# Routed experts in blocks of 64 rows on two column halves of TensorE

## What was changed

A block is 64 rows. The h2 rows are stored by `route` as high and low 16-bit halves, and as two half rows of 512 columns each, so that a gather brings 128 half rows with one row of 2 KB in each partition. TensorE transposes the 16-bit halves with one f16 matmul each. `gate` and `up` share a buffer, and one matmul of 512 columns takes 256 of gate and 256 of up; its stationary operand has 64 columns, and two matmuls in turn write partitions 0 to 63 and 64 to 127 of one bank. Products of a block come after the hidden product of the next block. Each expert has at least two blocks. GpSimd walks all blocks in pairs with rows, indices and outputs doubled, and waits for the scatter before only where an expert begins. The block table is made with blocks in partitions and turned by two matmuls. `route` also splits the first expert's up weights. The core of the diff:

```diff
-BLK = 128
+BLK = 64
+HALF_D, HALF_FF = D // 2, FF // 2
...
-LAST_BLOCK = SEQ * TOPK // BLK + EXPERTS - 2
-NBMAX = LAST_BLOCK + 5
+MIN_BLOCKS = 2
+LAST_BLOCK = SEQ * TOPK // BLK + (EXPERTS - TOPK) * MIN_BLOCKS
+NBMAX = P
+assert LAST_BLOCK + 4 <= NBMAX
...
+            def rows_hi(n, par):
+                act.wait_ge(h2_ready, n + 1)
+                if not (isinstance(n, int) and n < 2):
+                    act.wait_ge(h2_out[par], 8 * (n - par))
+                act.activation(h2_split[:, par, :, 0, :], h2[:, par, :].rearrange("p (h n) -> p h n", h=2), ACT.Copy).then_inc(h2_hi, 1)
...
+            def rows_lo(n, par):
+                dve.wait_ge(h2_hi, n + 1)
+                dve.tensor_tensor(h2_split[:, par, :, 1, :], h2[:, par, :].rearrange("p (h n) -> p h n", h=2),
+                                  h2_split[:, par, :, 0, :], ALU.subtract).then_inc(h2_lo, 1)
...
-            for part in range(2):
-                weights_hi(act, keep, "gate", 0, 0, part)
+            rows_hi(NT - 1, 1)
+            for n in ("gate", "up"):
+                for part in range(2):
+                    weights_hi(act, keep, n, 0, 0, part)
...
-    step.did(dve.tensor_scalar(nb, nb, 1.0, None, ALU.max))
+    step.did(dve.tensor_scalar(nb, nb, float(MIN_BLOCKS), None, ALU.max))
...
-        slots = sb("slots", [P, NTABLE, SLOT], I32)
-        source = sb("source", [P, 1], I32)
-        target = sb("target", [P, 1], I32)
-        xe = sb("xe", [P, D])
-        xT = [sb(f"xT{s}", [P, DC, P], F16) for s in ("hi", "lo")]
-        act_g = sb("act_g", [P, FF])
-        hid = sb("hid", [P, FF])
-        hidT = [sb(f"hidT{s}", [P, FC, P], F16) for s in ("hi", "lo")]
-        y_out = sb("y_out", [P, D])
-        g_ps, h_ps = bank("g_ps"), bank("h_ps")
-        u_ps = [bank(f"u_ps{i}") for i in range(2)]
-        x_ps = [bank(f"x_ps{i}") for i in range(2)]
-        y_ps = [bank(f"ye_ps{i}") for i in range(2)]
+        slots = sb("slots", [P, NBMAX + PBLK, SLOT], I32)
+        source = [sb(f"source{i}", [P, 1], I32) for i in range(2)]
+        target = [sb(f"target{i}", [P, 1], I32) for i in range(2)]
+        xe = sb("xe", [P, 2, HALF_D])
+        ident16 = sb("ident16", [P, P], F16)
+        xT = [sb(f"xT{s}", [P, DC, BLK], F16) for s in ("hi", "lo")]
+        act_g = sb("act_g", [P, HALF_FF])
+        hid = sb("hid", [P, HALF_FF])
+        hidT = [sb(f"hidT{s}", [P, FC, BLK], F16) for s in ("hi", "lo")]
+        y_out = sb("y_out", [P, 2, HALF_D])
+        gu_ps, h_ps, y_ps = (bank(n) for n in ("gu_ps", "h_ps", "ye_ps"))
+        x_ps = [bank(f"x_ps{s}") for s in ("hi", "lo")]
+        h2_rows = io["h2"].rearrange("t (h n) -> (t h) n", h=2)
+        x1_rows = io["x1"].rearrange("t (h n) -> (t h) n", h=2)
+        lanes = [slice(h * BLK, (h + 1) * BLK) for h in range(2)]
...
+        def over_pairs(eng, first, unit, finish):
+            first()
+            pairs = (eng.value_load(tables[0:1, TOTAL_OF:TOTAL_OF + 1], min_val=EXPERTS * MIN_BLOCKS, max_val=LAST_BLOCK) + 1) // 2
+            for p in range(2):
+                unit(0, p)
+            with eng.Fori(1, pairs) as i:
+                for p in range(2):
+                    unit(i, p)
+            finish(pairs)
...
+        SPLITS = (((("gate", 0),), (("gate", 1), ("up", 0))), ((("up", 1),), (("down", 0), ("down", 1))))
...
+            def gather(p):
+                pool.indirect_dma_start(xe[:, p, :], None, h2_rows,
+                                        bass.IndirectOffsetOnAxis(ap=source[p][:, 0:1], axis=0)).then_inc(xe_in, 16)
+            def scatter(p):
+                pool.indirect_dma_start(x1_rows, bass.IndirectOffsetOnAxis(ap=target[p][:, 0:1], axis=0), y_out[:, p, :], None,
+                                        compute_op=ALU.add).then_inc(y_stored[p], 16)
...
+            def landed(i, p, j):
+                new = entry(pool, NEW_OF, j, 0, 1)
+                wait_alone(pool, y_stored[p], 16 * i + 16 * new, pool_passed)
+            def unit(i, p):
+                j = 2 * i + p
+                load_slots(j + 3)
+                zeroth = isinstance(j, int) and j == 0
+                if not (isinstance(j, int) and j < 2):
+                    wait_alone(pool, y_stored[1 - p], 16 * i + 16 * p, y_free)
+                wait_alone(pool, x_full, j + 1, pool_passed)
+                pick(source[p], j + 2, SOURCE)
+                if not zeroth:
+                    pick(target[1 - p], j - 1, TARGET)
+                wait_alone(pool, picked, 3 if zeroth else 2 * j + 3, pool_passed)
+                wait_alone(pool, xe_in, 16 * j + 32, pool_passed)
+                gather(p)
+                if not zeroth:
+                    if not isinstance(j, int):
+                        landed(i, p, j - 1)
+                    wait_alone(pool, y_ready, j + 1, pool_passed)
+                    scatter(1 - p)
+                wait_alone(pool, slots_in, 16 * j + 64, pool_passed)
...
+            def blk(j, split, early=(), late=()):
                 act.wait_ge(g_full, j + 1)
-                act.wait_ge(hid_ready, 2 * j + 1)
-                act.activation(act_g[:, :], g_ps[:, :], ACT.Silu, scale=1 / WS).then_inc(act_ready, 1)
-                rows_hi(j + 1, 0)
-                act.wait_ge(h_full, j + 2)
-                act.activation(hidT[0][:, :, :], h_ps[:, :].rearrange("p (k t) -> p k t", k=FC), ACT.Copy).then_inc(h_hi, 1)
-                rows_hi(j + 1, 1)
-                if more:
-                    more()
+                if not (isinstance(j, int) and j == 0):
+                    act.wait_ge(hid_ready, j)
+                act.activation(act_g[:, :], gu_ps[:, 0:HALF_FF], ACT.Silu, scale=1 / WS).then_inc(act_ready, 1)
+                rows_hi(j + 1)
+                for n, part in early:
+                    split(n, part)
+                act.wait_ge(h_full, j + 1)
+                act.activation(hidT[0][:, :, :], h_ps[:, 0:HALF_FF].rearrange("p (k t) -> p k t", k=FC), ACT.Copy).then_inc(h_hi, 1)
+                for n, part in late:
+                    split(n, part)
...
+            def rows_lo(j):
+                dve.wait_ge(x_full, j + 1)
+                dve.tensor_copy(xT[1][:, :, :], x_ps[1][:, :].rearrange("p (k t) -> p k t", k=DC)).then_inc(x_lo, 1)
+            def outputs(j):
+                dve.wait_ge(y_full, j + 1)
+                dve.wait_ge(y_free, j + 1)
+                gate = slots[:, :, :].bitcast(F32)[:, ds(j, 1), GATE] if not isinstance(j, int) else slots[:, :, :].bitcast(F32)[:, j:j + 1, GATE]
+                dve.scalar_tensor_tensor(out=ring(y_out, j), in0=y_ps[:, :], scalar=gate, in1=g2b[:, :],
+                                         op0=ALU.mult, op1=ALU.mult).then_inc(y_ready, 1)
...
+            def blk(j, split, early=(), late=()):
+                zeroth = isinstance(j, int) and j == 0
                 dve.wait_ge(act_ready, j + 1)
+                if not zeroth:
+                    dve.wait_ge(h_full, j)
+                dve.scalar_tensor_tensor(out=hid[:, :], in0=gu_ps[:, HALF_FF:FF], scalar=1 / WS, in1=act_g[:, :],
+                                         op0=ALU.mult, op1=ALU.mult).then_inc(hid_ready, 1)
+                rows_lo(j + 1)
+                for n, part in early:
+                    split(n, part)
                 dve.wait_ge(h_hi, j + 1)
+                dve.tensor_tensor(hidT[1][:, :, :], h_ps[:, 0:HALF_FF].rearrange("p (k t) -> p k t", k=FC), hidT[0][:, :, :],
                                   ALU.subtract).then_inc(h_ready, 1)
+                if not zeroth:
+                    outputs(j - 1)
+                for n, part in late:
+                    split(n, part)
...
+            def rows_T(j):
+                rows = ring(xe, j).bitcast(F16)
+                for a in range(2):
+                    for c in range(DC // 2):
+                        cols = slice(a * HALF_D + c * P, a * HALF_D + (c + 1) * P)
+                        ins = pe.matmul(x_ps[a][:, c * P:(c + 1) * P], rows[:, cols], ident16[:, :], start=True, stop=True)
                 ins.then_inc(x_full, 1)
+            def hidden_T(j):
+                pe.wait_ge(hid_ready, j + 1)
+                for c in range(FC // 2):
+                    ins = pe.transpose(h_ps[:, c * P:(c + 1) * P], hid[:, c * P:(c + 1) * P], ident[:, :])
+                ins.then_inc(h_full, 1)
+            def hidden(j, par):
+                pe.wait_ge(x_hi, j + 1)
+                pe.wait_ge(x_lo, j + 1)
+                for c in range(DC):
+                    k = c // 2 + DC // 2 * (c % 2)
+                    for rows, low in ((0, 0), (0, 1), (1, 0)):
+                        for h in range(2):
+                            ins = pe.matmul(gu_ps[lanes[h], :], xT[rows][:, c, :],
+                                            keep["gate_up"][low][:, par, k, :, h * HALF_FF:(h + 1) * HALF_FF],
+                                            start=(c == 0 and rows == 0 and low == 0), stop=(c == DC - 1 and rows == 1))
+                ins.then_inc(g_full, 1)
```

(186 more changed lines are left out.)

218 lines of the change are left out of this document (78 added, 140 removed).

## The program it belongs to

```python
def hier_moe(h, ...):                      # h: 2048 x 1024, FF = 512, 32 experts
    p_grp = softmax(h @ w_grp + b_grp);  w_g, g_idx = top_k(p_grp, 1)
    logit_e = (h @ w_rt + b_rt)[group g_idx]
    w_e, e_idx = top_k(softmax(logit_e), 2)
    gate = w_g * w_e / sum(w_e)
    # tokens sorted by expert, each expert padded to whole blocks
    def expert_block(xe, e):
        return (silu(xe @ w_gate[e]) * (xe @ w_up[e])) @ w_down[e]
    return zeros_like(h).at[token].add(y * gate)

x_lat = x_lat + g2 * hier_moe(h2, ...)
return rmsnorm(x_lat, final_g)
```

## The kernel as it stood

| | |
|---|---|
| median of three runs | 2872.47 us (2871.89 to 2874.08) |
| the profiled execution | 2875.04 us, its span 2873.4 us |
| PE, DVE, ACT, GpSimd busy over the span | 2573.6, 1598.9, 1445.1, 911.1 us |
| attention and before | up to about 1650 us |
| route | up to about 1961 us, when the first rows for the experts are there |
| experts | 1961 to 2817 us: PE 818.28 us busy, DVE 611.18, ACT 447.77, GpSimd 245.14, DMA share 0.84, 283 GB/s |
| the same, 2100 to 2700 us | PE 578.98 of 600 us, DVE 434.73, granted clock 1.00, DMA share 0.87 |
| the stretch 2700 to 2760 us | PE 55.67 of 60 us, DVE 48.01, DMA share 0.99, 341 GB/s |
| blocks of 128 rows | 47 (scatters of the page) |

### Its profile

One profiled execution on the slowest core, in us unless ns is written; L12 is line 12 of the kernel. 1 busy time (PEld: TensorE's weight loads), 2 busy tenths in 40 slices (PEclk: granted clock), 3 DMA queues, 4 the chain that ended last, 5 costly groups with the idle time before them and its releaser, 6 DMA issues. The chain is left out here.

```text
span 2873.4 us, 56511 instructions
## 1 busy us (share of the span) xinstructions
PE 2573.6 (90%) x19498; PEld 1616.5 (56%) x19499; DVE 1598.9 (56%) x2701; ACT 1445.1 (50%) x2127; POOL 911.1 (32%) x568
## 2 busy tenths in 40 slices
PE   6898779999999999999999799945999999999991
PEld 2455446666666666666666455523666565555551
DVE  3567635454545454544545344556666779676863
ACT  3556546465656556565656222215444556444633
POOL 0000025454545545453636200222223223223220
PEclk9999889999999999999999899867999999999996
DMA  7222038686767768585858743446877989887957
GB/s 247 89 89 105 33 76 164 113 157 118 151 121 152 140 128 159 109 159 98 156 104 156 211 140 117 121 158 234 300 234 234 322 296 372 295 294 261 356 170 263
DMA packets 761439, 517.24 MB, mean 180 GB/s; under 512 B 617352, under 2 KB 635144, under 8 KB 761360
## 3 DMA queue, kind: packets, MB, share of 16 engines
q1 hardware_dynamic: 742352, 457.79, 57.8%
q0 software_dynamic: 19040, 58.86, 8.0%
HBM read 307.31 MB, written 59.57 MB: 128 GB/s over the span
## 5 line engine op out<-in xcount | busy, mean ns | idle before, releaser
L858 POOL TENSOR_TENSOR attend_split<-attend_prob,attend_split 128x1024 f16<-128x1024 f32 (+1 forms) x256 | 601.6, 2371 | 572.6 <-ACT attend_split L908 572.6
L901 ACT ACTIVATE attend_prob<-attend_s_ps,attend_neg_max 128x1024 f32<-128x1024 f32 (+1 forms) x384 | 342.9, 896 | 418.5 <-DVE attend_neg_max L986 418.5
L980 DVE TENSOR_REDUCE attend_mx<-attend_s_ps 128x1 f32<-128x512 f32 (+1 forms) x640 | 395.2, 636 | 194.5 <-PE attend_s_ps L1087 179.7
L97 PE MATMUL attend_o_ps<-attend_v,attend_pT 128*128 128x128 f16 x2304 | 394.2, 220 | 7.7 <-DMA attend_pT<-attend_split 7.1
L99 PE MATMUL attend_o_ps<-attend_v,attend_pT 128*128 128x128 f16 x2304 | 394.3, 220 | 0.0
L98 PE MATMUL attend_o_ps<-attend_v,attend_pT 128*128 128x128 f16 x2304 | 394.2, 220 | 0.0
L908 ACT ACTIVATE attend_split<-attend_prob 128x1024 f16<-128x1024 f32 (+1 forms) x256 | 297.2, 1161 | 4.1
L1083 PE MATMUL attend_s_ps<-attend_kThi,attend_qThi 128*128 128x512 f16 (+1 forms) x640 | 229.6, 359 | 22.3 <-ACT attend_prob L901 13.5
L97 PEld LDWEIGHTS attend_o_ps<-attend_v,attend_pT 128*128 128x128 f16 x2304 | 225.6, 98 | 9.9 <-DMA attend_pT<-attend_split 4.6
L1085 PE MATMUL attend_s_ps<-attend_kThi,attend_qTlo 128*128 128x512 f16 (+1 forms) x640 | 229.7, 359 | 0.0
L1086 PE MATMUL attend_s_ps<-krT_hi,qrT 128*128 128x512 f16 (+1 forms) x640 | 229.7, 359 | 0.0
(11 more groups left out here) (284 smaller groups left out, 5494.2 us busy)
## 6 DMA issues: line engine op xcount, KB each, us to landing
shared<-in_w_up SPq DMA_DIRECT2D x64, 1024.0 KB, 9.8
down_raw<-in_w_down SPq DMA_DIRECT2D x64, 1024.0 KB, 9.1
shared<-in_w_gate SPq DMA_DIRECT2D x32, 1024.0 KB, 9.3
gate_raw<-in_w_gate SPq DMA_DIRECT2D x32, 1024.0 KB, 10.3
shared<-in_mod_w SPq DMA_DIRECT2D x8, 2048.0 KB, 7.9
project_x_t<-in_xc SPq DMA_DIRECT2D x9, 1024.0 KB, 8.4
attn<-attend_o_out SPq DMA_DIRECT2D x128, 64.0 KB, 1.6
route_at<-attn SPq DMA_DIRECT2D x16, 512.0 KB, 3.8
```

Source lines behind the costliest of these rows:

```text
L97: pe.matmul(out, lhs[0], rhs[0], start=first, stop=False)
L858: pool.tensor_tensor(split[part][par][:, 1, :], prob[:, cols[part][0]:cols[part][1]], split[part][par][:, 0, :], ALU.subtract).then_inc(lo ...
L901: act.activation(prob[:, k0:k1], row[:, k0:k1], ACT.Exp, bias=neg_max[:, 1:2], scale=SOFTMAX_SCALE, accum_out=rsum[:, n:n + 1]).then_inc(s ...
L980: step.did(dve.tensor_reduce(mx[:, c:c + 1], s_ps[:, c, 0:SB[c][1]], AX.X, ALU.max))
```

## A guess before measuring

The prediction took DMA as the nearer bound (740 us, 795 at 0.93 busy), beside GpSimd turns of 9 to 10.5 us. A stage of 815 us, 41 less, and 10 less around it gave 2821 us, range 2755 to 2900.

## Measured

The kernel needs nearly the same time, 0.49% more.

The changed kernel takes 2887.25 us (median of four runs, 2879.07 to 2889.67) against 2873.27 us before, beside it. The ratio is 1.0049, with a 95% interval of 1.0035 to 1.0062: slower by 14 us. The profiled execution took 2879.07 us, the fastest of the four; it was granted 0.943 of TensorE's full clock, the other three (2886.7 to 2889.7 us) 0.937 to 0.939.

What follows compares the result with a forecast made beforehand.

Steps and rivals of the forecast that it cites:

- two matmuls of 64 columns on different partition halves run at once: Experts stage, TensorE: paired half-width matmuls overlap, so 64 rows cost 24 + 12 slots, 7.7 us before transposes.
- a block then costs about 8.7 us of TensorE: Experts stage: 64 rows with transposes take about 8.7 us; 82 blocks make 713 us, about 105 less.
- 80 to 84 blocks: Experts stage: block count up from 47, as padding shrinks but each expert has at least two; 82 used.
- 9 to 10.6 us for each of an expert's first two blocks: Experts stage, DVE: time per block with waits for ACT; DVE's work is 19.4 us per expert, 620 us.
- DMA is the nearer bound: Experts stage: weight queue 550 us plus software queue 189 us, 740 us; at 0.93 busy 795 us.
- the stage lasts 815 us: Experts stage: estimated length 815 us, 41 less than before.
- GpSimd's turns: Experts stage: 82 turns, each with a slot load of 7.6 us and a scatter, estimated at 9 to 10.5 us.
- 10 us are won around the stage: Outside the experts stage: 10 us less, from earlier splitting of the first expert's up weights and a smaller block table.
- The milder way to slower: Experts stage: GpSimd turns of 11 us give 2915 us in all; slower by any way had chance 0.31.
- The top of the estimate: Experts stage, GpSimd: upper end of the estimated 9 to 10.5 us a turn, over 82 turns.

## Review

### Why the prediction was wrong

Forecast were 2821 us and faster (chance 0.63), in a range of 2755 to 2900 us; measured were 2887 us and slower by 0.49%.

The main cause of the measured outcome: TensorE's work for the experts did shrink as intended, to 8.9 us per 64 rows, but a block of 64 rows is so short that rows gathered two blocks ahead come too late. In the profiled execution TensorE stood 59.5 us for gathered rows and lost about 29 more at the lower clock behind these waits. With the rows gathered three blocks ahead and nothing taken away, the kernel took 2803.0 us, 84 us less than the 2887.3 us of the change, and 2.5% less than the kernel before; the row waits fell to 4.4 us.

Point by point:

- That two matmuls of 64 columns on different partition halves run at once, and that a block then costs about 8.7 us of TensorE: right. A pair starts every 0.216 us, and undisturbed blocks follow each other by 8.9 us. The Trainium skill, page "TensorE: Matmul & The Clock Gate", section "Measured speedup vs the span model", has 2.38 times for three column tiles of 32; the pairs here reach the full 2 times.
- That there would be 80 to 84 blocks: right, 80.
- That DVE, with six weight splits per expert (fp32 weights turned into high and low 16-bit halves, 2.29 us each), needs 9 to 10.6 us for each of an expert's first two blocks: about right. Where experts of two blocks follow each other, a block takes 10.6 to 11.0 us, and with the rows in time mostly 11.0 and 8.9 us by turns, 20 us for both. TensorE waited 32.5 us for the last split of the up weights and lost 7 us at the lower clock behind four of these waits.
- That DMA is the nearer bound, 740 us of work and 795 us at 0.93 busy: the work was about right (a share of 0.88 over 864 us is 760 us), but it did not end the stage. With a third of the weight bytes the kernel took 2801.0 us, about the same as the 2803.0 us with all bytes and the longer lead, in which the share was 0.95 over the stage of 790 us.
- That the stage lasts 815 us because the DMA engines need 795 and GpSimd's turns (slot load, gather, scatter) 9 to 10.5 us a block: this is the step that failed. It took the largest of several bounds side by side and put at nothing what TensorE would wait for rows in between and what the clock would cost behind such waits. These two terms measured 59.5 and 29 us, and the stage 864 us. The turn is a chain through other engines: outputs on DVE (behind a weight split), scatter, slot load, copies, gather, landing. Its end was late by 3 us once in most experts of three blocks, which added to TensorE's 8.9 us instead of hiding under it, and the clock made 4.9 us of it in the block looked at. The length of a turn was not far off: with the longer lead the turns followed each other by 9.7 us on average, as fast as TensorE went, though each issue was no shorter. The top of the estimate, 82 turns of 10.5 us, is 861 us and would have given the stage.
- That 10 us are won around the stage: about 4 us were. The stage began at 1961 us as before, and what follows the last outputs took 52.7 us against 56.6.
- The milder way to slower that was named, GpSimd turns of 11 us and 2915 us, came near in its numbers (blocks of 10.7 us on average, 2887 us) but not in its mechanism: GpSimd was not the pace of every block, as 30 of 79 blocks went by in 8.9 us, and from 2100 to 2700 us it spent 172.6 us waiting for DVE's outputs. That 2887 us lies inside the range of 2755 to 2900 us owes as much to the width of the range.

GpSimd's busy time in the stage went from 245 to 421 us, since issuing a gather or a scatter of 128 half rows costs as much as one of 128 rows (1.0 and 1.6 us undisturbed in both kernels), and there are 80 turns instead of 47.

Not expected at all was that DVE's splits hold GpSimd. A gather issued beside a split takes 2.9 us instead of 1.0. With the splits cut to a quarter the mean fell from 1735 to 1091 ns, though the DMA engines were fuller (busy share 0.98 where it had been 0.91); with a third of the weight bytes it stayed at 1783 ns, though they were emptier (0.59). So the splits stretch the issues and the load of the DMA engines does not. The Trainium skill, page "SBUF — State Buffer", section "Who interferes with whom", says that a DVE instruction with two SBUF inputs contends with a GpSimd instruction that reads SBUF. The traces agree: a split reads the raw and the high weights from SBUF, and a copy of one element per partition ended within 0.02 us of the split beside it. This stretch is one link of the late chain and not enough for a wait by itself: with the rows gathered three blocks ahead the mean issue was 1930 ns and the row waits were gone.

With the first split of an expert moved behind the outputs, so that three splits ran back to back, the kernel took 2927.9 us. That was not for rows, whose waits fell to 51.5 us: TensorE waited about 35 us more for DVE's splits and for what DVE did behind them, and lost 31 us more at the lower clock.

Still open: about 10 us of the stage that no wait and no clock row names, the 11.5 us of small waits that came with the longer lead, and what would remove the 32 to 35 us of waits for the last split, which stand with whole splits in the changed kernel as with a third of the weight bytes and with the longer lead.

### What to carry to other kernels

When a block is made smaller, first list what is paid per block and not per row: here a slot load of 7.5 us and a gather of 6.6 us to landing (8.7 us in the block shown), and 128 half rows to address each way. A prefetch distance counted in blocks shrinks with the block, so scale it: one block more of lead was worth 84 us, and turned the change from a loss of 0.5% to a gain of 2.5%. And bounds set side by side (TensorE 8.9 us, GpSimd 9 to 10.5 us) only give the larger one if each has slack to run ahead of the other; with a lead of two, TensorE's waits were added on top. A last check is to add up the losses: waits of 95 us and 39 us at the lower clock explain 134 of the 144 us by which 79 blocks took longer than 8.9 us each.

### What the hardware showed

- Two f16 matmuls with 64 stationary columns each, writing partitions 0 to 63 and 64 to 127 of one bank, start mostly 3 or 4 ns apart, and a pair follows every 0.216 us for 512 moving columns, the rate of one full matmul.
- After a wait of 3.1 us TensorE's granted clock over the next 5.3 us was 0.68, and that stretch took 1.8 us longer. After 16 waits of about 2 us (for the splits) the products with gate and up took 5.4 us as ever in twelve blocks, and 7.0 us in four.
- DVE's weight splits (two operands in SBUF, 2.29 us each) stretch GpSimd's copies from 0.23 up to 2.65 us, the issue of a gather from 1.0 to 2.9 us and that of a scatter from 1.6 up to 3.7 us. ACT's part of the split alone does not: 23 gathers beside it took 0.99 to 1.04 us.
